# Forgetting attention: two rounds of transposes in one visit between projection steps

### What does this kernel compute?

```python
def forgetting_attention(q, k, v, log_f):
    # softmax(q k^T / sqrt(d) + c_t - c_s) v over s <= t, c = cumsum(log f)
    ...
    def block(inp):
        q_b, c_b, start = inp
        logits = (jnp.einsum('bqhd,bkhd->bhqk', q_b, kf)
                  + c_b[..., None] - c_k[:, :, None, :])
        q_pos = start + jnp.arange(Q_BLOCK)
        logits = jnp.where(key_pos[None, :] <= q_pos[:, None], logits, -jnp.inf)
        return jnp.einsum('bhqk,bkhd->bqhd', jax.nn.softmax(logits, axis=-1), vf)

# each layer of the first block
o_fox = rms_norm(o_fox, fox_norm[i].reshape(FOX_HEADS, FOX_DH)).reshape(B, L, FOX_WIDTH)
h = h + jnp.concatenate([o_gla, o_fox], axis=-1) @ w_out[i]
h = h + conv_ffn(rms_norm(h, ffn_norm[i]), w_up[i], conv_w[i], conv_b[i], w_down[i])
```

### What was edited?

In the loop over the rounds of a unit, the visit no longer ends after every round but after every second one and after the last. So rounds 0 and 1, into banks 2 and 3, are issued in one visit; the third round, where there is one, has its own. The visits of a unit go from 6, 5, 6 to 5, 4, 5. The rate at which visits are taken in this part goes from 0.65 to 0.54 a step. Every engine's part of the list follows: ScalarE's copies of the two rounds stand next to each other as well.

```diff
-RATE_STATE, RATE_OUT, RATE_FOX, RATE_INDEX, RATE_HEADS = 0.5, 0.75, 0.65, 0.33, 0.62
+RATE_STATE, RATE_OUT, RATE_FOX, RATE_INDEX, RATE_HEADS = 0.5, 0.75, 0.54, 0.33, 0.62
...
                 for r in range(fox_rounds(u) if u < 12 else 0):
                     step("ft", l, u, r)
                     if kind == 0 and p and r == 2:
                         step("nsum", l, p - 1, 1)
                     last_query()
-                    yield
+                    if r % 2 or r == fox_rounds(u) - 1:
+                        yield
```

### Where does the old version spend its time?

The page is one execution under the profiler, slowest core; times in us unless marked ns, Lnnn a source line. Parts: engine busy times, 40 slices in busy tenths (PEclk is TensorE's granted clock), DMA queues, the critical chain, the costliest instruction groups (busy, mean ns, idle before and its releaser), DMA issues.

```text
span 2207.9 us, 39505 instructions
## 1 busy us (share of the span) xinstructions
PE 2180.5 (99%) x15687; PEld 1999.2 (91%) x15687; DVE 1427.7 (65%) x2673; ACT 1074.2 (49%) x2045; POOL 149.0 (7%) x245
## 2 busy tenths in 40 slices
PE   9999999999999999999999999999999999999998
PEld 8799999999997899999899889978899888998997
DVE  5356699559744466798398566869454465863664
ACT  5356556347533465556276534222344444552652
POOL 4111100000000011100000010110000000000001
PEclk9999999999999999999999999999999999999999
DMA  6666678786335446674454272777512122543551
GB/s 212 203 163 165 184 195 234 227 235 190 131 108 156 162 116 167 188 196 143 124 175 160 80 191 98 211 202 207 146 68 68 67 95 88 157 159 118 183 173 51
DMA packets 106434, 341.92 MB, mean 155 GB/s; under 512 B 15126, under 2 KB 19196, under 8 KB 103692
## 3 DMA queue, kind: packets, MB, share of 16 engines
q1 hardware_dynamic: 91900, 228.87, 31.0%
q0 software_dynamic: 13632, 109.23, 21.1%
q10 hardware_dynamic: 720, 1.31, 0.2%
HBM read 337.23 MB, written 106.99 MB: 201 GB/s over the span
## 4 chain that ended last, share of the span: by engine, by line
PE 90%; DVE 5%; ACT 3%; issue 2%; DMA 0%; POOL 0%; SPq 0%; ACTq 0%; DVEq 0%; POOLq 0%
PE G L1486 52%; PE G L1523 18%; PE G L1602 7%; PE X L1523 3%; DVE wL L2500 1%; PE X L1823 1%; PE X L1910 1%; PE X L1775 1%; ACT wH L1963 1%; PE X L1799 1%; PE X L1894 1%; PE X L1562 1%; PE X L1879 1%; PE X L1486 1%; PE X L1866 0%
## 5 line engine op out<-in xcount | busy, mean ns | idle before, releaser
L1963 ACT ACTIVATE wH<-raw 128x512 fp32r<-128x512 f32 (+3 forms) x751 | 496.0, 682 | 431.0 <-PE G L1486 347.4
L2500 DVE TENSOR_TENSOR wL<-raw,wH 128x512 fp32r<-128x512 f32 (+3 forms) x751 | 561.4, 760 | 217.3 <-ACT wH L1963 213.9
L1486 PE MATMUL G<-aH,wH 128*128 128x264 f32 (+3 forms) x1680 | 432.1, 319 | 3.1 <-DVE aL L2513 2.4
L1486 PE MATMUL G<-aH,wL 128*128 128x264 f32 (+3 forms) x1680 | 413.9, 308 | 0.0
L1486 PE MATMUL G<-aL,wH 128*128 128x264 f32 (+3 forms) x1680 | 413.8, 308 | 0.0
L1486 PEld LDWEIGHTS G<-aH,wH 128*128 128x128 f32 (+1 forms) x1680 | 273.6, 188 | 23.0 <-DVE aL L2513 2.4
L1486 PEld LDWEIGHTS G<-aH,wL 128*128 128x128 f32 (+1 forms) x1680 | 271.7, 187 | 16.4
L1486 PEld LDWEIGHTS G<-aL,wH 128*128 128x128 f32 (+1 forms) x1680 | 271.9, 188 | 13.0 <-issue 0.2
L1523 PE MATMUL G<-seven,wH 128*128 128x256 f32 (+2 forms) x1200 | 220.7, 283 | 6.2 <-issue 3.5
L1523 PEld LDWEIGHTS G<-seven,wH 128*128 128x128 f32 x1200 | 184.4, 188 | 9.1 <-issue 6.6
L2661 DVE TENSOR_TENSOR hT<-G,hT 128x528 f32<-128x528 f32 (+1 forms) x83 | 58.0, 699 | 199.6 <-PE G L1486 199.3
(11 more groups left out here) (412 smaller groups left out, 3979.9 us busy)
## 6 DMA issues: line engine op xcount, KB each, us to landing
raw<-weights SPq DMA_DIRECT2D x175, 512.0 KB, 4.0
raw<-weight_sums SPq DMA_DIRECT2D x200, 256.0 KB, 2.9
weight_sums<-weights POOLq DMA_DIRECT2D x72, 704.0 KB, 6.5
raw<-weights SPq DMA_DIRECT2D x151, 256.0 KB, 2.9
raw<-weights SPq DMA_DIRECT2D x48, 704.0 KB, 4.2
weight_sums<-weight_sums POOLq DMA_DIRECT2D x24, 704.0 KB, 4.6
weight_sums<-weights POOLq DMA_DIRECT2D x24, 640.0 KB, 6.6
weight_sums<-weights POOLq DMA_DIRECT2D x24, 448.0 KB, 4.9
```

The source lines that it names most:

```text
L1486: done = e.matmul(m.pair(i)[0:M, bank, 0:n], a[:, k, 0:M], b[:, kx, lo - t0:lo - t0 + n], start=(k == 0 and c == 0), stop=(k == nk - 1 and ...
L1963: e.activation(m.high(i)[:, c], m.raw(i)[:, c], ACT.Copy).then_inc(s.w_hi, 1)
L2500: e.tensor_tensor(m.low(i)[:, c], m.raw(i)[:, c], m.high(i)[:, c].bitcast(F32), ALU.subtract).then_inc(s.w_lo, 1)
```

### How fast was the old version?

| | before |
|---|---|
| median of 3 runs | 2209.91 us (2209.88 to 2210.12) |
| the profiled execution | 2209.43 us, span 2207.9 us |
| mean granted TensorE clock | 0.999 |
| TensorE matmuls busy | 2180.5 us, 99% of the span, 15687 instructions |
| TensorE weight loads busy | 1999.2 us, 91% |
| VectorE busy | 1427.7 us, 65% |
| ScalarE busy | 1074.2 us, 49% |
| GpSimd busy | 149.0 us, 7% |
| chain of work that ended last | TensorE 90%, VectorE 5%, ScalarE 3%, issue 2% |
| transposes of this attention (L1799) | 240, from 133.5 to 881.2 us of the span |

### Did it help?

About level: a run takes 0.28% more time than it did.

The changed kernel takes 2216.99 us (median of 10 runs, 2215.12 to 2218.34) against 2209.89 us (10 runs beside it, 2209.48 to 2211.80): a ratio of 1.0028, 95% interval 1.0020 to 1.0037. It is slower by 7.1 us.

What follows compares the result with a forecast made beforehand. TensorE, busy 99% of the span, was taken to set the time. Merged visits -0.5 us, row waits +1 us and some of the 1.6 us old waits gone summed to about -0.5 us: 2209.4 us, range 2206 to 2213.

Steps and rivals of the forecast that it cites:

- new waits of TensorE for ScalarE: In the attention's TensorE stream: the sum added only a wait for normalised rows, and no wait for ScalarE's results.
- 71 visits at 0.65 and 59 at 0.54 make 109 steps each: Attention, per layer: the rescaled pace keeps 109 steps, so the attention should end where it ended.
- a wait for normalised rows: Second round needs the second head's row some 0.4 us earlier: 0.2 us wait in about half of 8 units, 1 us.
- a merged visit saves 0.02 us: TensorE's transposes: 0.77 us for eight against 0.70 in two rounds, 0.09 us less for leaving; times 24, -0.5 us.
- the old waits of 1.6 us for copies: TensorE's waits for copies out of PSUM, 1.6 us in the whole kernel: some may go, against the added row wait.
- The stated danger: ScalarE's two 0.6 us copies in a row, behind queued work, delay what follows 0.2 us in 24 visits: 2214.5 us.
- The chance given to slower: Whole kernel: chance 0.12 of slower, against 0.74 for the same by the 0.2% measure and 0.14 for faster.

### Why was the prediction wrong?

The prediction was 2209.4 us, no change, with a range up to 2213; measured were 2217.0.

- **Main cause.** The new pattern of visits put two uses on TensorE within one projection step (0.73 us) of their producers, in each layer, and put casts ahead of the producers on ScalarE. The multiplication of the eighth of twelve units waits 1.23 us for ScalarE's copies, which stand behind three casts of 0.5 to 0.65 us, the first of them itself held up 0.84 us by VectorE. The first norm sum of the last unit waits 1.04 us for a copy and a square behind two weight casts, the first of which may not start until the last multiplication is done. From start to start each place loses 1.30 us, four places 5.2 us. With these two places alone put into the kernel before, everything else unchanged, the attention stage of both layers ended 5.3 us later (5.8 us in the changed kernel) and the kernel took 2216.0 us. With the eighth unit's transposes two steps earlier and the sum one step later in the changed kernel, it took 2211.4 us against 2209.8 before.
- **The step that failed.** The prediction put new waits of TensorE for ScalarE at nothing in its sum. It argued that 71 visits at 0.65 and 59 at 0.54 make 109 steps each, so that the attention should end where it ended, and added only a wait for normalised rows. The 109 steps were right within one, since the last sum comes one step later. But an average of 1.85 steps between visits says nothing of a single gap. The gaps are 2 and at times 1, and where a 1 falls is decided by the running sum of the rate. The prediction compared averages, and went through no particular gap between a producer and its user; the term left out measured 5.2 us.
- **What the visits are worth.** It was said that no work goes away and that a merged visit saves 0.02 us: eight transposes 0.77 us against 0.35 + 0.35, and one return to the projections of 0.09 us less. Eight in a row take 0.79 us, so that the saving is 0.09 - 0.09 = 0.00 us and not 0.02. This term was right in kind and nothing in size.

```profile
146.48 1.03 PE L1800 MATMUL X<-ident,Sb 128*128 128x128 f32 x8
147.27 0.49 PE L1487 MATMUL G<-aH,wH 128*128 128x264 f32 x2
```

- **The normalised rows and the old waits.** A wait of 0.2 us in half of the units with three rounds was expected, 1 us in all, and the sum came to -0.5 us only if about as much of the old waits of 1.6 us for copies went. The wait for rows is 0.5 us in the whole kernel, 0.4 before, and the 1.6 us stayed. Instead the second round of these units waits for the logarithm of the norm, 1.0 us in four times, since that frees the PSUM bank, and 0.9 us in two waits of the norm sum for copies, which the prediction did not name, are gone. From start to start all these small changes leave about +0.5 us. That they stay small, as in the sum, is luck: neither went as it was said.
- **The stated danger.** ScalarE's copies behind other work in its queue were named as the strongest way to the other side, but as 0.2 us in each of 24 visits, 2214.5 us. At the eighth unit this was the mechanism, and it was mis-sized in both respects: most of the 24 visits show no wait, and this one shows 1.2 us in each layer. The other place, 1.0 us in each layer, is no pair of copies but a copy and a square, and was not named. The chance given to slower, 0.12, was too low.
- **The order on ScalarE.** With only ScalarE's copies of the eighth unit moved ahead of the casts in its own order and TensorE's order kept, the kernel took 2214.5 us, 2.5 us less than the changed one. So two copies in a row, one step ahead of their use, cost little; the casts ahead of them cost most of the 1.30 us. The Trainium skill, "TensorE: Matmul & The Clock Gate", section "Architectural detail: the array is 16× 32×32, not 1× 128×128", says that ScalarE and VectorE work strictly first in, first out, without TensorE's ability to pull weight loads ahead. By that rule, the trace agrees: ScalarE stood idle for 0.84 us before a cast that waited for VectorE, and the copies behind that cast started 1.2 us later than in the run where they stood first (210.66 against 209.48 us).
- **The rest of the time.** 7.1 us is the difference of the medians, with an interval of 4.4 to 8.2 us; 5.8 us is that of the attention stage. The 0.6 us between the four places and 5.8 are the balance of small waits in the two layers, the new ones for the logarithm of the norm against the older ones that are gone, and 0.1 us that was there ahead of this attention. 1.4 us of the profiled execution lie in the last feed-forward network, at unchanged order of work and a granted clock of 1.00. The kernel before itself falls into two groups: of 30 executions 16 took 2208.6 to 2209.8 us and 14 took 2210.8 to 2211.6, none between. If the ten times of each kernel beside the result are parted likewise (before up to 2210.1 and from 2211.1, after up to 2215.9 and from 2216.6, a cut made by eye), the differences of the group medians are 5.6 and 5.8 us. So the 1.3 us beyond the attention stage are taken for scatter, which is argued and not shown; why a stretch runs at one pace or the other stays open.

### What carries over to other kernels?

When background work is woven into a stream at a rate, a change of rate or of the number of visits reshuffles every distance between a producer and its user, and the average distance can stay while single ones halve. List the distances before and after, by steps, beside what stands ahead of the producer on its own in-order engine, and look at the shortest ones. An entry that itself waits, as the weight cast that waited for the last multiplication, is costly there: ScalarE sat idle for 1.90 us and then still had the casts to do. Moving three entries of the list per layer took back 4.1 of the 5.8 us here. In a stream that is 99% busy, merging small visits is worth only its entry and exit, here nothing: two rounds of 0.35 us and a return of 0.09 us less against 0.79 us for the merged pair.

### What did the runs show of the hardware?

Matmuls of 256 columns in an identical order ran at 0.112 us each in one execution and 0.116 us in another over the stretch of 2100 to 2120 us, at a granted clock of 1.00 in both. From about 2090 to 2130 us this makes 1.4 us, a quarter of the effect that was looked for. The start of the first matmul with the second layer's output weights, ahead of that stretch, told the kernels apart more finely than the totals did: it came later than before by 5.80 us in the changed kernel, 5.29 with the two places alone in the kernel before, 3.45 with only ScalarE's order mended, 3.30 with only the transposes earlier, and 1.68 with the sum later as well.
